# Moving tiles of 288 columns, 16 of them zero, in the linear layers of a decoder trunk

## The diff under test

The high and low parts of `x` and `hid` get rows of LP = 288 columns, of which the last 16 are set to zero (for `x` once, for `hid` at each SwiGLU, since its place is shared with other tiles). The matmuls of the products read all 288 and write 288 columns of a bank; what reads the bank afterwards reads 272 as before. The matmuls on `lr_hi`, `lr_lo` stay at 272. The tile `xr` shares its place with other phases' tiles, so that all fits.

```diff
-        x_hi, x_lo = sb("x_hi", [P, DT_, L], F32R), sb("x_lo", [P, DT_, L], F32R)
+        x_hi_wide, x_lo_wide = sb("x_hi", [P, DT_, LP], F32R), sb("x_lo", [P, DT_, LP], F32R)
+        x_hi, x_lo = x_hi_wide[:, :, 0:L], x_lo_wide[:, :, 0:L]
...
-        xr = sb("xr", [P, L])
...
-            hid_hi, hid_lo = ps("hid_hi", [P, FT, L], F32R), ps("hid_lo", [P, FT, L], F32R)
+            xr = ps("xr", [P, L])
+            hid_hi_wide, hid_lo_wide = ps("hid_hi", [P, FT, LP], F32R), ps("hid_lo", [P, FT, LP], F32R)
+            hid_hi, hid_lo = hid_hi_wide[:, :, 0:L], hid_lo_wide[:, :, 0:L]
...
-                            o, wh, wl = bank[b][:, 0:L], w_hi[:, s, P * j:P * j + P], w_lo[:, s, P * j:P * j + P]
+                            o, wh, wl = bank[b][:, 0:xh.shape[2]], w_hi[:, s, P * j:P * j + P], w_lo[:, s, P * j:P * j + P]
...
-            x_parts, hid_parts = (x_hi, x_lo), (hid_hi, hid_lo)
+            x_parts, hid_parts = (x_hi_wide, x_lo_wide), (hid_hi_wide, hid_lo_wide)
...
-                            o, wh, wl = bank[s][:, 0:L], w_hi[:, s, P * k:P * k + P], w_lo[:, s, P * k:P * k + P]
-                            nc.tensor.matmul(o, wh, x_hi[:, k, :], start=(k == 0), stop=False)
-                            nc.tensor.matmul(o, wh, x_lo[:, k, :], start=False, stop=False)
-                            last = nc.tensor.matmul(o, wl, x_hi[:, k, :], start=False, stop=(k == DT_ - 1))
+                            o, wh, wl = bank[s][:, 0:LP], w_hi[:, s, P * k:P * k + P], w_lo[:, s, P * k:P * k + P]
+                            nc.tensor.matmul(o, wh, x_hi_wide[:, k, :], start=(k == 0), stop=False)
+                            nc.tensor.matmul(o, wh, x_lo_wide[:, k, :], start=False, stop=False)
+                            last = nc.tensor.matmul(o, wl, x_hi_wide[:, k, :], start=False, stop=(k == DT_ - 1))
...
+                for wide in (hid_hi_wide, hid_lo_wide):
+                    steps.link(nc.vector.memset(wide[:, :, L:LP].bitcast(F32), 0.0))
...
+            for wide in (x_hi_wide, x_lo_wide):
+                steps.link(nc.vector.memset(wide[:, :, L:LP].bitcast(F32), 0.0))
             dve.wait_ge(loaded, 32)
```

More of the change, by code:

```diff
@@ L137, in build @@
             ps = lambda name, shape, dt=F32: place.enter_context(nc.sbuf_tensor(name, shape, dt))
+            ps("xr_under_sb", [P, L])
             qkv = ps("qkv", [P, 24, L])
@@ L142, in build @@
             ps = lambda name, shape, dt=F32: place.enter_context(nc.sbuf_tensor(name, shape, dt))
+            ps("xr_under_mla", [P, L])
             lat = ps("lat", [P, 6, L])
```

## What the kernel has to compute

```python
def _swiglu(h, w_in, w_out):                     # w_in 1024 x 5632, w_out 2816 x 1024
    gate, up = jnp.split(h @ w_in, 2, axis=-1)
    return (jax.nn.silu(gate) * up) @ w_out
# per layer:
#   h += 0.5 * post_norm(SwiGLU_1(pre_norm(h)))
#   h +=       post_norm(mixer(pre_norm(h)))     # its own h @ w_in and o @ w_out
#   h += 0.5 * post_norm(SwiGLU_2(pre_norm(h)))
```

## Where the time went without the edit

| | |
|---|---|
| time, median of 3 runs | 2777.89 us (2772.85 to 2780.83) |
| span of the profiled execution | 2769.1 us |
| TensorE matmuls | 2525.7 us busy, 91% |
| TensorE weight loads | 2441.0 us, 88% |
| GpSimd | 1840.1 us, 66% |
| VectorE | 1652.8 us, 60% |
| ScalarE | 1040.9 us, 38% |
| DMA | 348.39 MB, mean 126 GB/s |

### One profiled run, no edit

The page is one execution under the profiler, slowest core; times in us unless marked ns, Lnnn a source line. Parts: engine busy times, 40 slices in busy tenths (PEclk is TensorE's granted clock), DMA queues, the critical chain, the costliest instruction groups (busy, mean ns, idle before and its releaser), DMA issues.

```text
span 2769.1 us, 51377 instructions
## 1 busy us (share of the span) xinstructions
PE 2525.7 (91%) x19334; PEld 2441.0 (88%) x19334; DVE 1652.8 (60%) x2063; ACT 1040.9 (38%) x1478; POOL 1840.1 (66%) x885
## 2 busy tenths in 40 slices
PE   7998989989987899999968888987899899898997
PEld 7998889989987899999958778876899899897997
DVE  7843358648633488289285844445685586325872
ACT  4443443433434443343445311112434434334342
POOL 6886368868864378877878722222688688664786
PEclk9999999999988999999968888776999999999999
DMA  5553235535533145535523300000356355342452
GB/s 185 171 197 128 93 108 180 194 119 173 197 104 99 61 137 182 174 129 174 175 72 115 99 1 1 1 1 1 114 175 199 120 168 196 120 154 69 159 185 103
DMA packets 89413, 348.39 MB, mean 126 GB/s; under 512 B 9952, under 2 KB 11104, under 8 KB 89184
## 3 DMA queue, kind: packets, MB, share of 16 engines
q1 hardware_dynamic: 89312, 347.01, 37.9%
HBM read 345.93 MB, written 1.05 MB: 125 GB/s over the span
## 4 chain that ended last, share of the span: by engine, by line
PE 78%; DVE 12%; POOL 4%; ACT 3%; issue 2%; DMA 0%; DVEq 0%; POOLq 0%; SPq 0%; ACTq 0%
PE bank L302 21%; PE bank L304 21%; PE bank L303 21%; PE bank L685 4%; PE bank L675 2%; DVE m L1304 2%; POOL w_lo L1140 2%; DVE acc L1263 1%; POOL x_lo L1165 1%; DVE x_lo L1256 1%; DVE rstd L1249 1%; PE bank L361 1%; POOL h L1152 1%; PE bank L362 1%; PE bank L363 1%
## 5 line engine op out<-in xcount | busy, mean ns | idle before, releaser
L1140 POOL TENSOR_TENSOR w_lo<-raw,w_hi 128x1024 fp32r<-128x1024 f32 (+2 forms) x608 | 1602.2, 2659 | 595.8 <-ACT w_hi L782 595.5
L302 PE MATMUL bank<-x_hi,w_hi 128*128 128x272 f32 x3412 | 1006.2, 295 | 34.9 <-POOL x_lo L1165 14.8
L304 PE MATMUL bank<-x_hi,w_lo 128*128 128x272 f32 x3412 | 996.3, 292 | 0.0
L303 PE MATMUL bank<-x_lo,w_hi 128*128 128x272 f32 x3412 | 991.6, 291 | 0.0
L782 ACT ACTIVATE w_hi<-raw 128x1024 fp32r<-128x1024 f32 (+2 forms) x608 | 660.4, 1115 | 235.5 <-PE bank L304 214.4
L302 PEld LDWEIGHTS bank<-x_hi,w_hi 128*128 128x128 f32 x3412 | 650.5, 191 | 47.5 <-issue 30.4
L303 PEld LDWEIGHTS bank<-x_lo,w_hi 128*128 128x128 f32 x3412 | 653.1, 191 | 0.3
L304 PEld LDWEIGHTS bank<-x_hi,w_lo 128*128 128x128 f32 x3412 | 651.3, 191 | 0.0
L1330 DVE TENSOR_TENSOR hid_lo<-hid,hid_hi 128x272 f32 (+1 forms) x176 | 416.6, 2367 | 20.2
L302 PE MATMUL bank<-hid_hi,w_hi 128*128 128x272 f32 x1408 | 406.3, 289 | 0.3 <-POOL w_lo L1140 0.3
L304 PE MATMUL bank<-hid_hi,w_lo 128*128 128x272 f32 x1408 | 406.5, 289 | 0.0
(11 more groups left out here) (276 smaller groups left out, 2880.2 us busy)
## 6 DMA issues: line engine op xcount, KB each, us to landing
raw<-in_ffn_in SPq DMA_DIRECT2D x352, 512.0 KB, 3.2
raw<-in_ffn_out SPq DMA_DIRECT2D x128, 704.0 KB, 4.0
raw<-in_sb_in SPq DMA_DIRECT2D x48, 512.0 KB, 3.2
raw<-in_rw_in SPq DMA_DIRECT2D x24, 512.0 KB, 3.6
raw<-in_sb_out SPq DMA_DIRECT2D x16, 512.0 KB, 3.2
raw<-in_mla_out SPq DMA_DIRECT2D x8, 512.0 KB, 3.6
raw<-in_rw_lora SPq DMA_DIRECT2D x8, 512.0 KB, 4.6
raw<-in_rw_out SPq DMA_DIRECT2D x8, 512.0 KB, 3.6
```

The source lines that it names most:

```text
L302: nc.tensor.matmul(o, wh, xh[:, k, :], start=start, stop=False)
L303: nc.tensor.matmul(o, wh, xl[:, k, :], start=False, stop=False)
L304: last = nc.tensor.matmul(o, wl, xh[:, k, :], start=False, stop=stop)
L1140: nc.gpsimd.tensor_tensor(w_lo[:, s, w], raw[:, s, w], w_hi[:, s, w], ALU.subtract).then_inc(lo_ready, 1)
```

## Expected

The prediction took TensorE, through the linear layers' matmuls, to bound the kernel. No change at the full clock plus 12 us at the low clock gave 2,778 + 12 = 2,790 us, range 2,710 to 2,880 us.

## Timing with the edit

New time over old: 1.0364, so slower.

| | before | after |
|---|---|---|
| time, median | 2775.68 us (2772.85 to 2780.83, 4 runs) | 2876.28 us (2872.51 to 2878.99, 4 runs) |
| ratio to before, 95% interval | | 1.0364 (1.0344 to 1.0383) |
| span of the profiled execution | 2769.1 us | 2876.4 us |
| mean granted clock | 0.934 | 0.938 |

The changed kernel takes 100.6 us longer, and the clock isn't the reason: its mean was not lower than before. The page of the kernel after: part 1, then the shares by line of part 4 that answer to the earlier trace rows, with the costliest matmul groups (busy us, mean ns of one, idle before).

What follows compares the result with a forecast made beforehand.

Steps and rivals of the forecast that it cites:

- The chain: Whole kernel: TensorE busy for 91% of the span, the linear layers' three matmuls holding 63% of the chain that ended last.
- the 2,659 ns: GpSimd's low part of a unit of eight blocks: 2,659 ns, against 3.0 us for the 24 matmuls that use it.
- 288 columns ask 120 ns, which fits under 126: Linear-layer matmuls at the full clock: 288 columns need 120 ns, starts are about 126 ns apart, so no change expected.
- a floor set by the load of the weights: Full-clock matmuls: the 13 ns above the columns most likely come from loading new 128x128 weights ahead of each matmul.
- The strongest rival on the slow side: All 15,612 matmuls: 13 ns added at any width, 6.7 ns more each, 104 us, about 2,875 us; slower overall had 0.48.
- The faster rival: All 15,612 matmuls: the 13 ns belong to width 272, about 122 ns each, 66 us less, 2,712 us; faster had 0.30.
- The low clock's share: Linear-layer matmuls at the low clock: 13 ns more each for an estimated 900 matmuls, 12 us.
- The zeroing: Zeroing of the pads: sixteen small VectorE writes and two at the start, off the path, so no cost.

## Afterwards

### Why the prediction was wrong

The main cause of the 100.6 us: each of the 15,612 matmuls of the linear layers takes longer for its 16 further columns, 6.4 ns on average, and TensorE had almost no slack to hide it. In a stretch at the full clock where nothing else limits, the pace went from 125.4 to 133.3 ns from start to start. With everything of the change kept but the matmuls back at 272 columns, the kernel took 2773.26 us, the 2773.95 of before (ratio 1.0001, 0.9991 to 1.0011). With 288 columns in only one of the three matmuls, it took 2797.36 us against 2773.33, and the pace was 127.8 ns, near a third of the way.

- **The chain was read rightly.** The forecast said that the matmuls of the linear layers set the time and that a matmul that grew would show in the end. It did: the two products of the eight SwiGLUs (the first on `x`, the second on `hid`) took 90.4 us longer. One row beside it was misread: the 2,659 ns that were given to GpSimd's work for a unit of eight blocks are the mean over units of all sizes; those of eight blocks take 2,502 ns. GpSimd had more slack than was said, and nothing of the forecast hangs on it.
- **The step that failed: "288 columns ask 120 ns, which fits under 126".** By it the forecast put the cost at the full clock at nothing, added 12 us for the low clock and came to 2,790 us. The matmuls started 13 ns further apart than 272 columns at 2.4 GHz need (12.0 in the stretch above), which wasn't so at 1.2 GHz, and the forecast took this for a floor set by the load of the weights. A floor there is, but lower: with two of three matmuls cut to 144 columns the pace stopped at 116 ns, and cutting the weights of these matmuls to half as well brought a triple from 0.35 to 0.303 us. At 272 columns halving the weights changed nothing (125.1 ns). At the low clock the same floor showed at 218 ns, under the 227 ns that 272 columns need there, so it doesn't show at this width at either clock. The old width already stood above the floor, and every added column was paid. Two widths at one clock would have told; a surplus over N/2.4 (N is the number of columns) at one width tells a floor from a surcharge only by guess.
- **The strongest rival on the slow side came closest.** "The 13 ns are added to the columns whatever their number" gave 104 us less what waits absorb, 2,875 us; 2876.28 us came out. That it agrees so well is in part luck: its size for one matmul was 6.7 ns, the stretch above shows 8.0 ns, which would make 125 us, and only 100.6 us of them arrived. In the Trainium skill, TensorE: Matmul & The Clock Gate, section Back-to-back issue gap, the gap of an isolated matmul is put at N/2.4 + 2.5 ns; an estimate by it is 115.8 ns for 272 columns and 122.5 ns for 288. These fp32r matmuls are not isolated, each follows another with its own load: they agree in that more columns take longer, but the surcharge measured here is 12 to 13 ns, and the measurement decides.
- **The faster rival fell.** If the 13 ns had belonged to the width 272, a matmul of 288 would have taken 122 ns. It took 133.3, with 13.3 ns above its columns. The rival's sum was also off: 15,612 x 4 ns are 62 us, not 66.
- **The low clock's share was sized rightly for one matmul, not in number.** The forecast gave each matmul at the low clock 13 ns more; the median distance of their starts went from 227 to 240 ns. But it took an estimated 900 such matmuls, 12 us. In the traces 491 of the 15,612 start at the low clock before and 422 after, some 6 us. As this was the only cost that the forecast had, that it said slower at all rests on 6 of the 100.6 us.
- **The zeroing was rightly left out,** with the new places of the tiles: the run with the matmuls alone put back shows nothing of them.

What the forecast didn't see at all is that the kernel stands on a knee: in the first product of each SwiGLU, TensorE and VectorE need nearly the same time. With two of three matmuls cut to 144 columns, VectorE never waits for TensorE there and takes 12.07 us for the two tiles that belong to 96 matmuls, 126 ns a matmul; the kernel before took 12.11 us for them. The first products of all eight SwiGLUs took 1,111.5 us before, 1,103.6 us with these narrow tiles, and 1,103.7 us with half the weights on top: VectorE doesn't get faster when TensorE does. This is the larger part of why 16 columns more in all three matmuls cost 100.6 us, while 16 fewer in two of three gave only some 25 us of the 60 to 70 that their columns are worth; a slightly lower granted clock in that run (0.925 to 0.931 against 0.932 to 0.937) is a smaller part, by an estimate 3 us in its profiled execution. The longer VectorE operations there stand beside GpSimd's work (`hid` 1.62 us beside it, 0.44 us in its pause). In the Trainium skill, SBUF — State Buffer, section SBUF: two separate sides, the port pair that VectorE and GpSimd share is an exclusive lock and the loser waits for the whole instruction; these durations agree with it, though no run here took GpSimd's work away to show it.

What stays open is where the 12 to 13 ns above the columns at the full clock come from. They are there at 272 and at 288 columns, they don't follow the size of the weight load, and they are absent at 1.2 GHz. A rate of some 2.17 columns per ns instead of 2.4 fits all three widths (256/118 = 2.17, 272/125.4 = 2.17, 288/133.3 = 2.16); a fixed surcharge would have to be 11, 12.0 and 13.3 ns. The 118 ns are worked out from a mix and stand close to the floor, and no run shows what sets the rate.

### What to carry to other kernels

Where matmuls follow each other without a gap and are longer than their weight loads, padding columns aren't free: here each cost 0.5 ns of every matmul at the full clock. Before a surplus over the columns is taken for a floor under which more work fits, look for the same operation at a second width, or measure one. And try a cost both ways: where another engine needs nearly the same time, more work on the first costs almost in full and less work gains little.

### What the runs showed that was not expected

- The pace by width in the gapless stretch at the full clock: 133.3 ns for 288 columns, 125.4 for 272, 118 for 256 (worked out from a mix), and a mean of 116 with two of three at 144.
- Weight loads limit these matmuls at about 116 ns for 128 weight columns at the full clock, and at about 218 ns at the low clock. In the Trainium skill, TensorE: Matmul & The Clock Gate, section LDWEIGHTS (loading the stationary operand), a load is put at P/1.2 ns, an estimate of 107 ns for 128 columns; the run with two of three matmuls at 144 columns shows a limit 9 ns above it at the full clock, and twice it at the low one.
- Halving the weight columns shortened a load's record from about 190 to 140 ns and, where the floor limited, a triple with two such loads by 0.047 us, 23 ns for each halved load, less than half of a load's 116.
- The kernel with two of three matmuls cut to 144 columns won only 37 us. In the first products of the SwiGLUs VectorE's 126 ns for each matmul held, and they won 8 us; the second products, limited by the weight loads, won 32 us; the rest won nothing. The core stood at the low clock for 511 us instead of 368, an estimate of up to 59 us that the narrow tiles gave back.
